# Chunk inversion of an RWKV-7 mixer: value products on GpSimd, a first product spread over both partition halves, other products placed among the parts

## The diff under test

Three things change in the inversion. The products of v with the bonus and the subtraction of its mean move from VectorE to GpSimd, where they stand among the masks: bonus times v after the masks of level 3, the subtraction after those of level 4, then Aak, Arb and Ark. In the first product of a level, for every second head the result goes to the partition half other than that of its operands, in the PSUM banks 4 and 5 instead of 0 and 1; ScalarE copies a part with three instructions instead of one, two of which cross the halves back. And the other products no longer stand between the levels: each is split in four and placed among the parts of a level, kt in level 1, at in level 2, the gate in level 3, the bonus in level 4, and the masked values in level 5.

```diff
@@ GpSimd @@
+            def eight(ap, i):
+                return ap[:, 512 * i:512 * (i + 1)].rearrange("p (h s) -> p h s", h=8)
+            def per_eight(ap, i):
+                return ap[:, 8 * i:8 * (i + 1)].unsqueeze(2).to_broadcast([P, 8, HD])
             of_level(1)
             of_level(2)
             of_level(3)
+            pool.wait_ge(sem("bonus_copied"), 2)
+            pool.wait_ge(sem("rwkv_copied"), 12)
+            pool.wait_ge(sem("invQ_mm"), 4)
+            for i in range(4):
+                pool.tensor_tensor(eight(ring_slot(0), i), eight(slot(0), i), per_eight(bonus, i), ALU.mult
+                                   ).then_inc(sem("v_parts"), 1)
             of_level(4)
-            for name in ("Arb", "Aak", "Ark"):
+            v_mean = gst[:, 0:32]
+            pool.wait_ge(sem("v_sum"), 1)
+            pool.tensor_scalar(v_mean, v_mean, 1.0 / HD, None, ALU.mult).then_inc(sem("v_parts"), 1)
+            pool.wait_ge(sem("v_parts"), 5)
+            for i in range(4):
+                pool.tensor_tensor(eight(slot(0), i), eight(slot(0), i), per_eight(v_mean, i), ALU.subtract
+                                   ).then_inc(sem("v_parts"), 1)
+            for name in ("Aak", "Arb", "Ark"):
...
@@ ScalarE @@
-                def level_products(lv):
-                    for i in range(4):
-                        act.wait_ge(sem("invQ_mm"), 4 * (lv - 1) + i + 1)
-                        act.activation(r_Q[:, i].rearrange("p h s -> p (h s)"), ps[:, i % 2, 0:8 * CH // 2], ACT.Copy
-                                       ).then_inc(sem("invQ"), 1)
+                def product_q(lv, i):
+                    act.wait_ge(sem("invQ_mm"), 4 * (lv - 1) + i + 1)
+                    src, other_half = (ps[:, bank, 0:8 * CH // 2].rearrange("p (h s) -> p h s", h=8)
+                                       for bank in (i % 2, 4 + i % 2))
+                    act.activation(r_Q[:, i, 0::2, :], src[:, 0::2, :], ACT.Copy)
+                    act.activation(r_Q[0:CH, i, 1::2, :], other_half[CH:2 * CH, 1::2, :], ACT.Copy)
+                    act.activation(r_Q[CH:2 * CH, i, 1::2, :], other_half[0:CH, 1::2, :], ACT.Copy).then_inc(sem("invQ"), 1)
...
+                for q in range(4):
+                    turned_bt(q)
+                for lv, other in ((1, turned_kt), (2, turned_at), (3, gate), (4, bonus_part), (5, turned_U)):
+                    product_q(lv, 0)
+                    product_q(lv, 1)
+                    other(0)
+                    product_q(lv, 2)
+                    other(1)
+                    product_q(lv, 3)
+                    other(2)
+                    other(3)
@@ VectorE, beside(lv, i) @@
-                        do(dve.tensor_reduce(v_sum[:, 8 * i:8 * (i + 1)], v, AX.X, ALU.add))
-                    if lv == 2:
-                        dve.tensor_tensor(eight(ring_slot(0), i), v, per_eight(bonus, i), ALU.mult).then_inc(sem("v_parts"), 1)
-                    if lv == 3:
-                        if i == 0:
-                            settle()
-                            dve.wait_ge(sem("v_parts"), 4)
-                        dve.scalar_tensor_tensor(v, per_eight(v_sum, i), -1.0 / HD, v, ALU.mult, ALU.add
-                                                 ).then_inc(sem("v_parts"), 1)
+                        ins = dve.tensor_reduce(v_sum[:, 8 * i:8 * (i + 1)], v, AX.X, ALU.add)
+                        if i == 3:
+                            ins.then_inc(sem("v_sum"), 1)
@@ TensorE @@
+                def masked_values(g):
+                    if g == 0:
+                        pe.wait_ge(sem("mat_masked"), 1)
+                        pe.wait_ge(sem("v_parts"), 9)
+                    def product(bank):
+                        for h, rows, at in units(g):
+                            ins = pe.matmul(bank[rows, at], r_Aak[rows, g // 2, h, :],
+                                            r_v[rows, g // 2, HD * h:HD * (h + 1)], start=True, stop=True)
+                        return ins
+                    turn(product)
...
-                        for h, rows, at in unit_blocks(i):
-                            ins = pe.matmul(ps[rows, i % 2, at], r_level[lv][rows, i // 2, h, :],
+                        for n, (h, rows, at) in enumerate(unit_blocks(i)):
+                            to = slice(CH, 2 * CH) if (n + n // 2) % 2 else slice(0, CH)
+                            ins = pe.matmul(ps[to, i % 2 if n // 2 % 2 == 0 else 4 + i % 2, at], r_level[lv][rows, i // 2, h, :],
                                             blocks(r_Y[rows, i // 2, h, :], lv, 1), start=True, stop=True)
...
+                    other = (None, lambda q: token_major(r_kt, q), lambda q: token_major(r_at, q), gate_features,
+                             bonus_features, masked_values)[lv]
                     q_part(0)
-                    for i in range(1, 4):
-                        q_part(i)
-                        y_part(i - 1)
+                    q_part(1)
+                    other(0)
+                    y_part(0)
+                    q_part(2)
+                    y_part(1)
+                    other(1)
+                    q_part(3)
+                    y_part(2)
+                    other(2)
                     y_part(3)
-                    if lv == 1:
-                        token_major(r_kt)
-                    if lv == 2:
-                        token_major(r_at)
-                    if lv == 3:
-                        gate_features()
-                        bonus_features()
-                    if lv == 4:
-                        pe.wait_ge(sem("mat_masked"), 3)
-                        pe.wait_ge(sem("v_parts"), 8)
-                        for g in range(4):
...
+                    other(3)
...
                     if q == 0:
                         pe.wait_ge(sem("invY"), 18 + 2 * t)
                         pe.wait_ge(sem("turned"), 24)
+                        pe.wait_ge(sem("mat_masked"), 3)
```

More of the change, by code:

```diff
@@ L941, in by_heads, with turned_bt, turned_kt, turned_at @@
                     return slice(8 * (q % 2), 8 * (q % 2 + 1))
-                def level_products(lv):
-                    for i in range(4):
-                        act.wait_ge(sem("invQ_mm"), 4 * (lv - 1) + i + 1)
-                        act.activation(r_Q[:, i].rearrange("p h s -> p (h s)"), ps[:, i % 2, 0:8 * CH // 2], ACT.Copy
-                                       ).then_inc(sem("invQ"), 1)
-                for q in range(4):
+                def product_q(lv, i):
[5 more added lines that the diff above has]
+                    act.activation(r_Q[CH:2 * CH, i, 1::2, :], other_half[0:CH, 1::2, :], ACT.Copy).then_inc(sem("invQ"), 1)
+                def turned_bt(q):
                     act.activation(r_btm[:, q // 2, by_heads(q), :], turned(q).rearrange("p (h s) -> p h s", h=8), ACT.Copy
                                    ).then_inc(sem("turned"), 1)
-                level_products(1)
-                for q in range(4):
+                def turned_kt(q):
                     act.activation(r_ktm[:, q // 2, by_heads(q), :], turned(4 + q).rearrange("p (h s) -> p h s", h=8),
                                    ACT.Copy).then_inc(sem("turned"), 1)
-                level_products(2)
-                for q in range(4):
+                def turned_at(q):
                     act.activation(r_AU[:, q // 2, by_heads(q), 0, :], turned(8 + q).rearrange("p (h s) -> p h s", h=8),
                                    ACT.Copy).then_inc(sem("turned"), 1)
-                level_products(3)
-                for q in range(4):
+                def gate(q):
                     act.activation(r_gT[:, 2 * q:2 * q + 2, :], turned(12 + q).rearrange("p (f n) -> p f n", f=2), ACT.Copy
                                    ).then_inc(sem("turned"), 1)
-                for q in range(4):
+                def bonus_part(q):
                     src = turned(16 + q).rearrange("p (f n) -> p f n", f=2)
@@ L968, in rwkv, with turned_U @@
                     ins.then_inc(sem("turned"), 1)
-                level_products(4)
-                for q in range(4):
+                def turned_U(q):
                     act.activation(r_AU[:, q // 2, by_heads(q), 1, :], turned(20 + q).rearrange("p (h s) -> p h s", h=8),
                                    ACT.Copy).then_inc(sem("turned"), 1)
-                level_products(5)
+                for q in range(4):
[9 more added lines that the diff above has]
+                    other(3)
                 for b in range(8):
@@ L1554, in beside @@
                             dve.wait_ge(sem("rwkv_copied"), 12)
-                        do(dve.tensor_reduce(v_sum[:, 8 * i:8 * (i + 1)], v, AX.X, ALU.add))
-                    if lv == 2:
-                        dve.tensor_tensor(eight(ring_slot(0), i), v, per_eight(bonus, i), ALU.mult).then_inc(sem("v_parts"), 1)
-                    if lv == 3:
-                        if i == 0:
-                            settle()
```

(60 more changed lines are left out.)

## What the kernel has to compute

```python
def _wkv7_scan(r, w, k, v, kk, kka):
    def step(S, inp):
        r_t, w_t, k_t, v_t, kk_t, kka_t = inp
        sa = jnp.einsum('bhvk,bhk->bhv', S, -kk_t)
        S = (S * w_t[:, :, None, :] + sa[..., None] * kka_t[:, :, None, :]
             + v_t[..., None] * k_t[:, :, None, :])
        y = jnp.einsum('bhvk,bhk->bhv', S, r_t)
        return S, y
...
    y = _wkv7_scan(r_h, heads(decay), k_h, v_h, kk, kk * heads(a).astype(f32))
    mu_y = jnp.mean(y, axis=-1, keepdims=True)
    var_y = jnp.mean(jnp.square(y - mu_y), axis=-1, keepdims=True)
    y = ((y - mu_y) * lax.rsqrt(var_y + GN_EPS)).reshape(bsz, seq, d)
    y = y * ln_g.astype(f32) + ln_b.astype(f32)
    bonus = jnp.sum(r_h * k_h * r_k.astype(f32), axis=-1, keepdims=True) * v_h
    y = (y + bonus.reshape(bsz, seq, d)) * g.astype(f32)
    return y.astype(h.dtype) @ w_o, v_first
```

## The kernel as it stood

| what | value |
|---|---|
| time, median of 3 runs | 1107.97 us (1107.34 to 1109.26) |
| time of the profiled execution | 1108.46 us |
| span of the profiled execution | 1106.7 us |
| mean granted TensorE clock | 0.977 |
| TensorE matmuls busy | 1030.9 us, 93% of the span |
| VectorE busy | 485.6 us, 44% |
| ScalarE busy | 470.5 us, 43% |
| GpSimd busy | 405.4 us, 37% |
| chain that ended last: TensorE, DMA, VectorE, ScalarE | 77%, 9%, 6%, 2% |

### Profiler output for the unedited kernel

One profiled execution on the slowest core, in us unless ns is written; L12 is line 12 of the kernel. 1 busy time (PEld: TensorE's weight loads), 2 busy tenths in 40 slices (PEclk: granted clock), 3 DMA queues, 4 the chain that ended last, 5 costly groups with the idle time before them and its releaser, 6 DMA issues.

```text
span 1106.7 us, 21044 instructions
## 1 busy us (share of the span) xinstructions
PE 1030.9 (93%) x9117; PEld 859.4 (78%) x9130; DVE 485.6 (44%) x718; ACT 470.5 (43%) x682; POOL 405.4 (37%) x322
## 2 busy tenths in 40 slices
PE   8999999999999999969999999999899989977676
PEld 6799889989998997859978999899788855533332
DVE  4042431111116588782377877876633462111102
ACT  6445445555457765414245343533655331200112
POOL 1889877989984251840300000000573300000000
PEclk9999999999999999979999999999999999988889
DMA  9855556555552542000239997877664979999995
GB/s 353 283 171 175 188 190 173 189 190 189 190 190 95 181 152 96 4 2 4 79 143 307 349 347 275 320 288 241 220 212 175 415 306 422 420 422 420 421 419 227
DMA packets 104867, 261.15 MB, mean 236 GB/s; under 512 B 6433, under 2 KB 61089, under 8 KB 91473
## 3 DMA queue, kind: packets, MB, share of 16 engines
q1 hardware_dynamic: 99424, 249.78, 61.5%
q10 hardware_dynamic: 5360, 10.17, 2.8%
HBM read 258.88 MB, written 1.05 MB: 235 GB/s over the span
## 4 chain that ended last, share of the span: by engine, by line
PE 77%; DMA 9%; DVE 6%; ACT 2%; issue 2%; SPq 2%; POOL 1%; DVEq 0%; POOLq 0%; ACTq 0%
PE ps L2052 18%; PE ps L2053 18%; PE ps L2054 18%; DMA ring<-in_w_expert_down 6%; DMA ring<-in_w_expert_gate 2%; PE ps L2837 2%; PE ps L2906 2%; PE ps L2810 2%; PE ps L2477 2%; PE ps L2465 2%; SPq L586 1%; POOL wlo L612 1%; DVE wkv L1557 1%; PE ps L2824 1%; PE ps L2273 1%
## 5 line engine op out<-in xcount | busy, mean ns | idle before, releaser
L612 POOL TENSOR_TENSOR wlo<-raw,whi 128x512 fp32r<-128x512 f32 x288 | 368.2, 1321 | 434.4 <-DVE diag L1181 243.1
L2052 PE MATMUL ps<-Hh,whi 128*128 128x256 f32 x832 | 237.2, 285 | 1.6 <-DVE Hl L1711 1.6
L2053 PE MATMUL ps<-Hl,whi 128*128 128x256 f32 x832 | 235.4, 283 | 0.0
L2054 PE MATMUL ps<-Hh,wlo 128*128 128x256 f32 x832 | 235.4, 283 | 0.0
L678 ACT ACTIVATE whi<-raw 128x2048 fp32r<-128x2048 f32 x114 | 215.5, 1910 | 25.5 <-PE ps L2054 20.4
L2052 PEld LDWEIGHTS ps<-Hh,whi 128*128 128x128 f32 x832 | 159.6, 192 | 1.5 <-issue 1.0
L2053 PEld LDWEIGHTS ps<-Hl,whi 128*128 128x128 f32 x832 | 159.6, 192 | 0.9 <-issue 0.2
L2054 PEld LDWEIGHTS ps<-Hh,wlo 128*128 128x128 f32 x832 | 159.6, 192 | 0.0
L2052 PE MATMUL ps<-whi,Fh 128*128 128x512 f32 x256 | 100.2, 391 | 0.0
L2053 PE MATMUL ps<-wlo,Fh 128*128 128x512 f32 x256 | 99.8, 390 | 0.0
L2054 PE MATMUL ps<-whi,Fl 128*128 128x512 f32 x256 | 99.7, 389 | 0.0
(11 more groups left out here) (417 smaller groups left out, 1768.4 us busy)
## 6 DMA issues: line engine op xcount, KB each, us to landing
raw<-in_ffn_w SPq DMA_DIRECT2D x64, 1024.0 KB, 5.3
arena<-in_w_ada SPq DMA_DIRECT2D x24, 1024.0 KB, 7.1
ring<-in_w_expert_up SPq DMA_DIRECT2D x19, 1024.0 KB, 26.5
ring<-in_w_expert_gate SPq DMA_DIRECT2D x18, 1024.0 KB, 22.1
ring<-in_w_expert_down SPq DMA_DIRECT2D x17, 1024.0 KB, 25.4
raw<-in_sgu_w_in SPq DMA_DIRECT2D x16, 1024.0 KB, 7.7
raw<-in_rwkv_w_rkv SPq DMA_DIRECT2D x12, 1024.0 KB, 5.0
arena<-in_w_expert_up SPq DMA_DIRECT2D x11, 1024.0 KB, 24.7
```

Of the source, the lines that this page charges most:

```text
L612: ins = pool.tensor_tensor(wlo[n % RING][:, at], raw[n % RING][:, at], whi[n % RING][:, at].bitcast(F32), ALU.subtract)
L2052: pe.matmul(o, sh, mh, start=start, stop=False, skip_group_check=True)
L2053: pe.matmul(o, sh, ml, start=False, stop=False, skip_group_check=True)
L2054: return pe.matmul(o, sl, mh, start=False, stop=stop, skip_group_check=True)
```

## On the chip

New time over old: 0.9842, so faster.

The changed kernel takes 1090.18 us (median of 4 executions, 1089.44 to 1092.92), against 1108.01 us before: the ratio is 0.9842, 95% interval 0.9823 to 0.9861. That is 17.8 us off.

The account below looks back on a forecast made before the run. TensorE was taken to bound the kernel in the inversion. The terms 10.2 + 2.9 + 7.6 - 4 - 0.9 gave 15.8 us off, so 1092 us, range 1087 to 1099.

Parts of the forecast that it names:

- VectorE shut out while GpSimd streams: Inversion: VectorE's first bonus product took 12.29 us, its sisters 0.65, blocked for two SBUF operands during GpSimd's masks.
- 10.2 us of TensorE's idle time: Inversion: TensorE's wait behind VectorE's first bonus product goes once the products are on GpSimd; 10.2 us saved.
- 2.9 us of slow clock: Inversion: TensorE's half-pace stretch after that wait goes too; about 2.9 us saved.
- The first product over four quadrants: Inversion: a part of the first product falls from 0.93 to about 0.55 us; 20 parts save 7.6 us.
- waits for the three copies and the switches: Inversion: y parts wait here and there for ScalarE's copies, plus switches between full and quarter tiles; 4 us lost.
- the last copy of the masked values ahead of the next stage: End of the inversion: this copy now stands before the next stage; 0.9 us lost.
- GpSimd's longer list: Inversion: GpSimd gets eight products of 1.28 us and ends near 492 us, before its results are needed.
- Carried to the end: Behind the inversion: what follows waits on this stage, so the 15.8 us gain carries to the end.
- The losses: Inversion: 4 us for waits and tile switches and 0.9 us for the last masked values' copy, taken off the gains.

## Looking back

### Why the prediction was right

**The main cause, 12.4 of the 19.4 us by which the stage behind the inversion begins earlier: GpSimd's unbroken run of masks kept VectorE's value product waiting, and TensorE behind it.** The prediction read the 12.29 us of the first bonus product as VectorE shut out while GpSimd streams, and took 10.2 us of TensorE's idle time and 2.9 us of slow clock for it, 13.1 us. With only the products moved to GpSimd the kernel took 1096.4 us instead of 1108, and the stage behind the inversion began 12.4 us earlier (508.98 us instead of 521.43). Three runs show that it is the waiting and not the product. Left on VectorE, with GpSimd held back until it was done, the product took 0.65 us. With GpSimd's run ended after 4 of the 12 masks it took 2.54 us and ended 0.55 us behind the run, as it had ended 0.55 us behind the last of the 12. And a second profile of the unchanged kernel, of an execution of 1095.9 us, shows the product starting at the same moment and taking 1.29 us, with a granted clock of 1.00 from 468 to 492 us. In the first profile the granted clock is 0.50, the lower of the two levels of 1.2 and 2.4 GHz, from 475.1 to 488.6 us; it was 1.00 up to 474.9 us, TensorE had done nothing since 472.3 us, and it stayed idle to 482.4 us.

The Trainium skill, "SBUF — State Buffer", section "Who interferes with whom", has a VectorE instruction with two SBUF inputs contend with a GpSimd instruction that reads SBUF, as the masks do. The kinds of instruction agree: beside the masks VectorE's transposes took 0.71 us and its additions with one operand in PSUM 0.42, as they do without them, its sums over the heads 0.64, and only instructions with two SBUF operands waited. The Trainium skill, "SBUF — State Buffer", section "Summary: rules for kernel authors", has the second one to issue blocked until the first one finishes. Here that holds for the 1.29 us, where the product ended 0.54 us behind the mask that was under way. It does not hold for the 12.29 us, during which nine more masks of 1.26 us began and ended; the measurement decides.

**What the prediction had too simple.** It took the shutting out as a rule for VectorE's operations with two SBUF operands. But in the very profile of the 12.29 us, an addition of two SBUF operands ahead of level 1 took 1.07 us beside the same run of masks, getting in behind its first. Nor does it strike in every execution: of 38 executions of the unchanged kernel, on two chips, five took about 1095.5 us, like the kernel in which nobody waits. Only one short and one long execution were profiled, so that for the others this is read from their times. Against the short ones the whole change is worth some 5 us, not 18. What decides who gets in stays open. Kernels in which no value product meets a long run of masks did not scatter so: with only the products moved to GpSimd, 10 executions lay between 1095.4 and 1099.1 us. Why ten of the 38 took 1116 us was not profiled and stays open; their mean granted clock was lower, 0.966 to 0.972 against 0.975 to 0.979 in those of 1107 to 1112 us.

**The first product over four quadrants: 7.6 us forecast, 8.6 measured.** The forecast came from other matmuls of this kernel that used all four, 17 ns each against 29. Two first products take 1.06 us for 64 matmuls, 17 ns each. With the first product put back into its own half, and one copy for a part instead of three, the kernel took 8.95 us more, 0.35 of them there before the inversion began. The forecast took 0.93 - 0.55 = 0.38 us for a part; in levels 1 to 4 it was 0.46, half of the 0.93, and in level 5 0.30, with a gap of 0.27 us in a second product whose cause stays open. The Trainium skill, "TensorEngine Tiling (Array Packing)", section "Key Properties", says that different tiles load weights and multiply in parallel; the 17 against 29 ns agree.

**The term that was mis-sized: waits for the three copies and the switches, 4 us forecast.** The forecast let second products wait here and there, since the copy of a part grows from 0.38 to 3 x 0.27 us. The copies came out as estimated, 0.278, 0.274 and 0.269 us, but at the places where the change puts other work between a first and a second product they are over in time: after the first two first products TensorE makes 0.58 us of transposes and then goes on. With the other products back between the levels they do stand in TensorE's way, for 2.6 us of idle time, and the kernel took 3.2 us more. What remains is the cost of the placement itself, seen where the first product stays in its half: 1.65 us, with 0.73 us in it for the last copy of the masked values ahead of the next stage (0.9 forecast, as a term of its own). So 4.9 us was forecast for both and about 1.65 measured, or 2.3 if what the quadrants gave less in level 5 was such a wait, and this is most of why the inversion got 19.3 us shorter and not 15.8.

**GpSimd's longer list: as forecast, off the path.** Its eight products took 1.04 to 1.06 us each and not the 1.28 of a mask, the masks ended at 489.9 us (492 forecast), and in the changed kernel the masked values, first made at 492.2 us, did not wait for them. Where the masks ended at 500.1 us instead, in the run that held GpSimd back, TensorE idled for 3 us.

**Carried to the end: all but 0.9 us.** The prediction let all of it reach the end. Behind the inversion some 330 us run alike in both kernels, and the last 257 us, with DMA busy 94 to 95% of the time, took 257.6 us instead of 256.7. TensorE's waits for DMA behind the inversion add up to 33.6 us instead of 31.6; what exactly took the 0.9 us was not tested.

The sum: 15.8 us and 1092 us were forecast, and the medians moved by 17.8 us to 1090.2, the profiled spans by 18.5. The two gains came from where they were expected. That the gain came out at this size hangs on the executions before: all four beside the result took 1107 to 1109 us, and against one of 1095.5 us it would have been some 5 us, with the same time after. The losses were put too high by 3.3 us and the quadrants too low by 1.0; against that stand 0.7 us too many for the products and the 0.9 us given back (15.8 + 3.3 + 1.0 - 0.7 - 0.9 = 18.5).

### What to carry to other kernels

The instruction that took many times the time of its sisters, and ended just behind another engine's unbroken run, was waiting, though the profile shows it as busy. It is worth trying to move one of the two, or to break the run, and to profile a second execution, as one profile shows only one outcome. Here one wait that cut GpSimd's run after four masks gave the same 12 us as moving eight products. Small matmuls that used two quadrants of four were worth spreading though the way back cost three copies instead of one, above all with other work of TensorE between a product and the reader of its copy. By the start of the stage behind the inversion the quadrants gave 3.9 us without the placement (508.98 to 505.11 us), the placement minus 2.0 without the quadrants, and both together 7.0.

### What the runs showed of the hardware that was not expected

- Whether VectorE gets its turn beside GpSimd differs from execution to execution: the same product, started at the same microsecond of the same kernel, took 1.29 us in one execution and 12.29 us in another. Where it got in, GpSimd paid: 1.73 us for the mask behind it instead of 1.28, and 17.50 us for 12 masks instead of 14.71.
- It differs within one execution too: beside one unbroken run of 26 masks an addition of two SBUF operands took 1.07 us and the product 12.29 us. In every case looked at the instruction ended 0.54 or 0.55 us behind the end of a mask; what differed was which mask it was.
- GpSimd made a product of 128x512 with an operand repeated along the innermost axis in 1.06 us, and a mask of the same size, with an operand repeated over the heads, in 1.29 us.
- A copy of ScalarE from 64 partitions to the other 64 took no longer (0.27 us for 128 columns) than one of 128 partitions in place (0.28 us).
